# Hybrid decoder layer on one core: six late expert rows among TensorE's dense tiles, and two routings cut into pieces

**Profile.** How to read it: one execution, slowest core, us unless ns; L and a number is a source line. 1 busy time by engine, 2 the same in 40 slices (tenths; PEclk the granted TensorE clock), 3 DMA queues, 4 the chain that set the end, 5 groups by cost and what they waited for, 6 DMA issues and landing times. The chain is left out here.

```text
span 1988.9 us, 20781 instructions
## 1 busy us (share of the span) xinstructions
PE 1844.5 (93%) x6863; PEld 1209.7 (61%) x6863; DVE 1388.7 (70%) x2403; ACT 599.5 (30%) x1085; POOL 953.4 (48%) x643
## 2 busy tenths in 40 slices
PE   7999999999999999888888878889988899999996
PEld 6888888888888888755455444434443554444442
DVE  5464453223334338898888888999998998898967
ACT  5444463345543530121111133332323640000001
POOL 5443343444332423464455566665655664444641
PEclk9999999999999999999888989999999899999998
DMA  8976454555554669999999999999999999999997
GB/s 213 245 171 146 137 191 158 191 190 188 183 163 150 209 228 395 350 392 418 416 417 416 412 414 405 399 411 398 416 409 403 405 400 411 408 410 391 386 413 289
DMA packets 159381, 633.76 MB, mean 319 GB/s; under 512 B 29291, under 2 KB 34483, under 8 KB 98995
## 3 DMA queue, kind: packets, MB, share of 16 engines
q0 software_dynamic: 73728, 424.74, 52.9%
q1 hardware_dynamic: 85552, 207.74, 32.0%
HBM read 742.49 MB, written 2.10 MB: 374 GB/s over the span
## 5 line engine op out<-in xcount | busy, mean ns | idle before, releaser
L578 POOL TENSOR_TENSOR w_lo<-raw,w_hi 128x1024 fp32r<-128x1024 f32 x112 | 273.8, 2445 | 425.0 <-ACT w_hi L703 424.7
L1701 PE MATMUL acc<-w_hi,t_hi 128*128 128x512 f32 x896 | 355.2, 396 | 0.0
L1703 PE MATMUL acc<-w_hi,t_lo 128*128 128x512 f32 x896 | 349.5, 390 | 0.0
L1702 PE MATMUL acc<-w_lo,t_hi 128*128 128x512 f32 x896 | 349.1, 390 | 0.0
L1076 DVE TENSOR_TENSOR w_lo<-raw,w_hi 128x1024 fp32r<-128x1024 f32 x112 | 151.9, 1356 | 265.2 <-ACT w_hi L703 265.1
L703 ACT ACTIVATE w_hi<-raw 128x1024 fp32r<-128x1024 f32 x224 | 237.0, 1060 | 329.8 <-PE acc L1703 297.1
L620 POOL DMA_INDIRECT u_ring<-in_peer_u_dram,idx x160 | 199.1, 1244 | 259.5 <-DVE dots L1518 180.0
L2050 PE MATMUL misc<-v_low,diag 128*128 128x512 f32 x408 | 208.7, 663 | 28.7 <-DMA v_low<-in_peer_v_dram,idx 24.6
L1514 DVE CUSTOM_DVE_ANT_0 junk<-u_ring,hn 128x1024 bf16<-128x1024 f32 x160 | 195.6, 1223 | 50.5 <-DMA u_ring<-in_peer_u_dram,idx 43.7
L1518 DVE CUSTOM_DVE_ANT_0 junk<-u_ring,hn 128x1024 bf16<-128x1024 f32 x160 | 195.3, 1221 | 0.0
L1703 PEld LDWEIGHTS acc<-w_hi,t_lo 128*128 128x128 f32 x896 | 168.5, 188 | 35.6
(11 more groups left out here) (318 smaller groups left out, 2695.2 us busy)
## 6 DMA issues: line engine op xcount, KB each, us to landing
u_ring<-in_peer_v_dram SPq DMA_DIRECT2D x48, 1024.0 KB, 8.8
raw<-in_w_in_dram SPq DMA_DIRECT2D x64, 512.0 KB, 5.8
raw<-in_xattn_wk_dram SPq DMA_DIRECT2D x32, 512.0 KB, 4.7
raw<-in_xattn_wv_dram SPq DMA_DIRECT2D x32, 512.0 KB, 3.8
raw<-in_w_out_dram SPq DMA_DIRECT2D x32, 512.0 KB, 4.5
raw<-in_xattn_wq_dram SPq DMA_DIRECT2D x32, 512.0 KB, 4.4
raw<-in_xattn_wo_dram SPq DMA_DIRECT2D x32, 512.0 KB, 4.9
praw<-in_peer_wq_dram SPq DMA_DIRECT2D x24, 512.0 KB, 8.7
```

What stands on the lines that cost most here:

```text
L578: nc.gpsimd.tensor_tensor(w_lo[:, j % RING, :, :], raw[:, j % RING, :, :], w_hi[:, j % RING, :, :].bitcast(F32), ALU.subtract).then_inc(lo ...
L1701: nc.tensor.matmul(o, xh, w_hi[:, s, kk, :], start=first, stop=False)
L1702: nc.tensor.matmul(o, xh, w_lo[:, s, kk, :], start=False, stop=False)
L1703: ins = nc.tensor.matmul(o, xl, w_hi[:, s, kk, :], start=False, stop=last)
```

**Old kernel.**

| what | value |
|---|---|
| median of 3 runs | 1992.44 us (1990.3 to 1995.59) |
| the profiled execution | 1991.1 us, span 1988.9 us |
| busy share of the span | PE 93%, DVE 70%, ACT 30%, POOL 48% |
| HBM over the span | 374 GB/s |
| 780 to 800 us | DVE busy 18.31 of 20, DMA share 0.98, 372 GB/s |
| 800 to 820 us | DVE busy 17.82 of 20, DMA share 0.94, 329 GB/s |
| 820 to 840 us | DVE busy 16.23 of 20, DMA share 0.91, 352 GB/s |
| 900 to 1000 us | DVE busy 87.44 of 100, DMA share 1.01, 416 GB/s |
| 1650 to 1700 us | PE busy 50.00 of 50, DVE 42.43, DMA share 1.01, 411 GB/s |
| 1850 to 1900 us | PE busy 50.00 of 50, DVE 46.84, DMA share 0.96, 391 GB/s |
| 1900 to 1950 us | PE busy 47.72 of 50, DVE 29.73, DMA share 1.01, 421 GB/s |

**Reference program.**

```python
s_top, i_top = lax.top_k(scores, PEER_TOPK)                 # 16 of 128 keys, twice for each of 8 heads
cand = s_top[..., 0, :, None] + s_top[..., 1, None, :]      # 16 x 16 pairs
cand_idx = i_top[..., 0, :, None] * PEER_KEYS + i_top[..., 1, None, :]
best, pos = lax.top_k(cand, PEER_TOPK)                      # 16 experts for each token and head
expert_idx = jnp.take_along_axis(cand_idx, pos, axis=-1)
gate = jax.nn.softmax(best, axis=-1)
...
u = jnp.take(expert_u, ic, axis=0)                          # 128 rows of 2048 for each token
act = jax.nn.gelu(jnp.einsum('ckd,cd->ck', u, xc), approximate=False)
vv = jnp.take(expert_v, ic, axis=0)
out = jnp.einsum('ck,ckd->cd', gc * act, vv)
...
return rms_norm(h + out, final_norm)
```

**Patch.** Six late rows (m = 56, 64, 72, 80, 88, 96) are TensorE's in place of the four, each right behind a dense tile (tile 23, 26, 28, 31, 34, 36) and so ahead of `y_done`. The last three `high` tiles stay behind `y_done`, in a row, and VectorE's `take_sums` waits for them. The diagonals are all made ahead of the squares. The routing of group 1 is cut into three pieces with three dots between them, that of group 2 begins after dot 3 of group 1 in place of dot 9, and `weights(0)` moves from behind dot 8 to behind dot 12.

```diff
@@ -412,7 +412,7 @@
         LATE = TILE0 - TOP
 
         SHARED = TILE0 - 3
-        PE_ROWS = tuple(range(LATE + 1, SHARED - 1, 3))
+        PE_ROWS, PE_TILES = (56, 64, 72, 80, 88, 96), (23, 26, 28, 31, 34, 36)
         BY_PE = len(PE_ROWS)
         FINISH = LATE + 6
 
@@ -1053,12 +1053,10 @@
                 period(p)
             nc.scalar.activation(warm[:, :], zeros[:, 0:1], ACT.Sqrt).then_inc(table_ready, 1)
             act.wait_ge(wts_ready, GROUPS)
-            for m in PE_ROWS[:3]:
+            for m in PE_ROWS:
                 late_diagonal(m)
             squares_0()
             scaled(0)
-            for m in PE_ROWS[3:]:
-                late_diagonal(m)
             for m in range(SHARED, TILE0):
                 late_diagonal(m)
             squares_1()
@@ -1582,6 +1580,7 @@
             def take_sums():
 
                 dve.wait_ge(v_used, TILE0 + BY_PE)
+                dve.wait_ge(tile_used, DENSE - 2)
                 dve.wait_ge(v_added, added_before(SHARED))
                 step(nc.vector.tensor_tensor(y_sum[:, 1, CW:], acc[:, :, :, :].rearrange("p a b c -> p (a b c)")[:, CW:], y_sum[:, 1, CW:], ALU.add))
 
@@ -1632,22 +1631,25 @@
             route(0)
             dot_products(0, 0, 0, range(0, 4))
             gates(0)
-            dot_products(0, 0, 0, range(4, 8))
             dve.wait_ge(scores_ready, 1)
-            route(1)
-            dot_products(0, 0, 0, range(8, TOP))
+            route_keys(1)
+            dot_products(0, 0, 0, range(4, 7))
+            route_pairs(1)
+            dot_products(0, 0, 0, range(7, 10))
+            route_experts(1)
+            dot_products(0, 0, 0, range(10, TOP))
             sum_dots(0, 0)
             gates(1)
-            dot_products(1, 1, 0, range(0, 8))
-            weights(0)
-            dot_products(1, 1, 0, range(8, 9))
+            dot_products(1, 1, 0, range(0, 3))
             dve.wait_ge(scores_ready, 2)
             route_keys(2)
-            dot_products(1, 1, 0, range(9, 11))
+            dot_products(1, 1, 0, range(3, 6))
             route_pairs(2)
-            dot_products(1, 1, 0, range(11, 13))
+            dot_products(1, 1, 0, range(6, 9))
             route_experts(2)
-            dot_products(1, 1, 0, range(13, 15))
+            dot_products(1, 1, 0, range(9, 12))
+            weights(0)
+            dot_products(1, 1, 0, range(12, 15))
             gates(2)
             dot_products(1, 1, 0, range(15, TOP))
             sum_dots(1, 1)
@@ -2057,7 +2059,7 @@
                 pe.wait_ge(diag_ready, n + 1)
                 for i, o in enumerate(high if m < SHARED else high[:1]):
                     ins = nc.tensor.matmul(o, diag[:, n % 4, :], v_slot(late_slot(m))[:, i * CW:(i + 1) * CW], start=False,
-                                           stop=m in (PE_ROWS[-1], TILE0 - 1) and (i > 0 or m >= SHARED))
+                                           stop=m == TILE0 - 1)
                 return ins
 
             def turn_lists(c):
@@ -2083,7 +2085,7 @@
 
             def dense_tile(t, c):
                 for i, o in enumerate((low, high)[c]):
-                    ins = nc.tensor.matmul(o, wT[c][:, t, :], u_ring[:, t % 3, i * CW:(i + 1) * CW], start=c == 1 and t == 0, stop=c == 0 and t == DENSE - 1)
+                    ins = nc.tensor.matmul(o, wT[c][:, t, :], u_ring[:, t % 3, i * CW:(i + 1) * CW], start=c == 1 and t == 0, stop=t == DENSE - 1 and (c == 0 or i > 0))
                 return ins
 
             def root_row():
@@ -2155,11 +2157,12 @@
                     pe.wait_ge(wT_scaled, 2 * BATCHES)
                 if t < DENSE - 3:
                     dense_tile(t, 1).then_inc(tile_used, 1)
+                if t in PE_TILES:
+                    take_late(PE_ROWS[PE_TILES.index(t)]).then_inc(v_used, 1)
             ins.then_inc(y_done, 1)
-            for i, m in enumerate(PE_ROWS):
-                take_late(m).then_inc(v_used, 1)
-                if i < 3:
-                    dense_tile(DENSE - 3 + i, 1)
+            for t in range(DENSE - 3, DENSE):
+                ins = dense_tile(t, 1)
+            ins.then_inc(tile_used, 1)
             pe.wait_ge(v_added, added_before(SHARED))
             nc.tensor.matmul(high[0], ident[:, :], y_sum[:, 1, 0:CW], start=False, stop=False)
             for m in range(SHARED, TILE0 - 1):
```

**Estimate beforehand.** It took full TensorE and a full shared DMA as bounds: low sums at 1961.2, less 3 us routing credit 1958.2, plus 28.5 to the last add, 8.9 us longer, 2001.3, leaned to 2000.5 us; 8 in 10 between 1986 and 2006.

**Effect.** Change in run time: +0.79%.

The changed kernel takes 2007.72 us (median of 4 runs, 2004.92 to 2008.54) against 1991.57 us for the kernel before (1990.3 to 1995.59; four runs, where the 1992.44 above is of three). The ratio is 1.0079, 95% interval 1.0068 to 1.0091: it is slower by about 16 us. The profiled execution took 2004.9 us, with a span of 2002.8 us, 13.9 us more than before.

The account below looks back on a forecast made before the run.

Parts of the forecast that it names:

- the direction: Whole kernel: slower than before, 8.9 us longer by the sum; chance of slower 0.60.
- From the first sums to the last add: VectorE behind the low sums: 25.4 us, some 1.7 us of it waits, becomes 28.5 with two adds of 2.4 us.
- 4.1 us saved at the last tiles: TensorE's last dense tiles: the 2.3 us wait and 1.8 us of longer products vanish, since the loads then lead.
- the 20.6 us of work: TensorE in the dense tiles: six rows at 3.43 us each, put ahead of the low sums.
- 3 us for the routing in pieces: Routing part: about half of VectorE's 6.5 us of gather waits saved and carried to the end.
- The further 0.8 us: Final estimate: leaning from 2001.3 down to 2000.5 us for a larger gain in front.
- VectorE arrive early: VectorE ahead of its first sums: with 4 adds fewer there, it arrives early and stands.
- its way to a faster kernel: VectorE and gathers set the end: routing gives all 6.5 us, slots free sooner, about 1985 us; faster 0.17.

Follow-up runs that it names:

- matching rows: Changed kernel with TensorE's rows 61, 69, 75, 85, 93, 99, each just reached by VectorE, for its six: 2006.30 us, ratio 1.0077 to the kernel before.

**Why the prediction was right in its direction and too small.**

The main cause of the 16 us (ratio 1.0079) is that TensorE has no idle time while it works through the dense tiles, and the six late rows stand ahead of the last low tile. The low sums of the first half were done at 1964.6 us in place of 1944.7, and VectorE, which had all its rows up to 117 added at 1956.9, stood 7.93 us for them. With the same kernel and no row for TensorE the low sums came at 1946.7 and the loss was 0.22% in place of 0.79%; with only the rows moved and the routing as before it was 0.80%. The time, 2007.72 us, lies above the 2006 us up to which the prediction went, because it took some 7 us off for two savings of which hardly anything came.

**Right: the direction, and where it is read.** The prediction took the end from the start of VectorE's first sums, held by TensorE's low sums, and not from the DMA or from VectorE's number of adds. From the first sums to the last add it expected 28.5 us; the trace has 28.3 (1964.80 to 1993.13), with the two adds more that were counted.

**Wrong: 4.1 us saved at the last tiles.** The prediction let the wait of 2.3 us for the last tile vanish, and with it the 1.8 us by which the products behind it ran longer, since the loads would lead once TensorE is later. But the ring holds three tiles, and a load is issued only when the tile three before it has been used for both halves; the last three tiles are then used for one half only, at 3.43 us each in place of 6.87. The last load begins at the moment TensorE leaves tile 44 of 0 to 47, however late that is. The chain of waits has it, in the kernel before and then in the changed one:

```profile
1930.42 9.09 DMA u_ring<-in_peer_v_dram
1939.55 5.30 PE misc L2086 x8
```

```profile
1951.03 9.99 DMA u_ring<-in_peer_v_dram
1961.06 3.71 PE misc L2088 x8
```

The load took 9.09 us before and 9.99 us after, and the wait grew from 2.3 to 2.9 us. The products behind it did run faster, 3.7 us in place of 5.3 (the granted clock was 0.86 from 1940 to 1950 in the kernel before, so part of that stretch at 1.2 GHz, and 1.00, all of it at 2.4 GHz, from 1960 to 1970 in the changed one), but not for the reason given: with the rows moved and the routing as before, a wait of 2.79 us was followed by products of 5.40 us again. The low sums moved by 19.9 us of the 20.6 us of work put ahead of them, and not by 16.5. This step was short by 3.4 us.

The Trainium skill, "DMA: Bandwidth & Descriptors", section "Issuing engines are not separate DMA queues", says that transfers from all queues interleave on the same 16 DMA engines. The trace agrees: the stretch from 1900 to 1950 is at 421 GB/s with late gathers and tiles together, and the last tile, 1 MB that would pass in an estimated 2.5 us at that rate, takes 9.99 us.

**Wrong: 3 us for the routing in pieces.** It was carried to the end as half of VectorE's 6.5 us of waits for gathers. With the routing alone changed the ratio was 1.0001 (0.9990 to 1.0011). VectorE's waits in that stretch did not fall, they rose to 9.0 us (8.9 with the routing alone changed, and 4.1 in the changed kernel with the routing as before). The further 0.8 us, taken off for a larger gain in front, had as little to rest on. Nor does the start of the dense tiles show a gain of the routing: TensorE began the first one 1.5 us earlier in the changed kernel (1616.2 against 1617.7), but it did so with the routing as before, too. And nothing of it was left one step later: the granted clock in the records from 1610 to 1620 was 0.83 in place of 1.00, the first eight products took 5.17 us in place of 3.70, and the second eight began at 1621.24, where they began at 1621.23 before. Over all the kernels run here they began between 1620.1 and 1623.1, so their single traces differ by up to 3 us before any row is moved.

**Missed: TensorE's rows hold their slots.** The prediction had VectorE arrive early, with four adds fewer ahead of it, and its way to a faster kernel (about 1985 us) even had slots come free sooner. It arrived 4.5 us later than before (1956.9 against 1952.4). The gathers are issued in order into twelve slots; a row that TensorE takes late keeps its slot, and GpSimd waited 50.5 us in five pieces for such rows, in which the DMA ran dry (362 GB/s from 1750 to 1800 in place of 408). With no row for TensorE VectorE began its first sums at 1951.8. In the changed kernel the late arrival is hidden: VectorE had to wait for the low sums in any case, and six rows chosen so that GpSimd waited 32 us in place of 50.5 took 2006.3 us, about the same. With three rows, 64, 80 and 96, it was open to see: the low sums were there at 1956.6, and VectorE came at 1962.1. With rows 70, 84, 98 it came at 1949.1. That is not the held slot alone: the kernel with rows 64, 80 and 96 also had one gather instruction of 14.59 us, at 1850, with the DMA at 318 GB/s in place of 397 around it, and what that one waits for is open. The timed runs of these two kernels, at a ratio of 1.0057 each, don't resolve the difference.

The sum then reads: the low sums, and so the first sums, start 12.4 us later (of which 4.5 us is how much later VectorE came, and 7.9 us its wait), the way to the last add is 2.9 us longer, and the rest behind it 1.5 us shorter: 13.9 us in the profiled executions, at the low end of the measured interval of 1.0068 to 1.0091 (13.5 to 18.1 us). Of the 16 us of the medians some 2 us are in no trace of the changed kernel, as the profiled execution was its shortest. Slow products behind the last wait, as with the routing put back (low sums at 1966.2 and a span 1.6 us longer), would be of that size. The prediction had 5.8, 3.1 and 0, so 8.9 us; the low sums were 6.4 us later than it had them (3.4 from the last tiles, 3.0 from the routing credit).

Letting VectorE add three more rows ahead of its first sums filled the 7.9 us and won 3.8 us in the median (2003.88 in place of 2007.72): the last add began 7.5 us earlier, and some 3 us were lost again behind it. What part of the six rows' loss would be left with both this and matching rows was not run.

**What to carry to other kernels.**

When work is moved ahead of a result on an engine without idle time, shift that result by the whole duration of the work and look up which wait of the consumer has slack; here 7.7 us of slack stood against 19.9 us. A wait for the last load of a ring doesn't go away when the consumer gets later, because the consumer's own progress issues that load. And before a slot in an in-order ring is given to a second, slower consumer, compare the time at which that consumer takes it with the time at which the first one would have: here TensorE took row 56 12 us later than VectorE had, and GpSimd stood 17.2 us for it. One long stop counts for more than its share: with three rows a stop of 19.9 us left the DMA at 281 GB/s for 20 us, and three stops of 19.8 us together did not.

**What the runs showed that was not expected.**

A gather instruction on GpSimd, which in the dense tiles mostly takes 1.0 to 2.1 us, took 14.59 us (three rows, at 1850.03) once GpSimd had issued 16 in a row from 1812 to 1841 us behind a held slot; the DMA moved 306 GB/s in the 20 us from 1860. With rows 61, 69, 75, 85, 93, 99 one took 16.74 us at 1854.62. The kernel before has one too, of 14.31 us at 1876.07, though from 1842 on its gathers had come singly, with 1.1 us between them; with the routing alone changed one took 9.53 us at 1872.34, and the changed kernel has none. So a burst is not needed for it, and what it waits for is not shown by any run.

The Trainium skill, "Perfetto Trace Analysis", section "DMA Instruction — SWDGE (GPSIMD)", says that the recorded end of such an instruction is the end of descriptor generation and not of the transfer. The trace agrees for the ordinary ones: about 1 us each, with the rows landing a median of 24 to 30 us after the issue in the kernel before.
